# Softmax values held stationary, log decays per tile of 256 columns, one pass for the last tile, and gate and up past feature 512 transposed

## The chip, the cores and the metric

The kernel runs on all 8 cores of one Trainium2 chip. The metric is the device time of the slowest core in microseconds. A lower time is better.

## The reference, cut to what matters

One block: a softmax attention with a window, sinks and 16 meta tokens beside a chunked gated linear attention (GLA), an output projection, and a SwiGLU feed-forward network. D_MODEL is 1024, SEQ 2048, D_FF 2816, CHUNK 64.

```python
sq, sk, sv, gq, gk, gv, gg, glr = jnp.split(rms_norm(h, norm1_w) @ w_in, bounds, axis=-1)
# softmax part: each query chunk reads the meta chunk, the chunk before and its own
s = jnp.einsum('bnqhgd,bnkhd->bnhgqk', qb, keys) * scale
m = jnp.maximum(jnp.max(s, axis=-1), sink)
p = jnp.exp(s - m[..., None])
p = p / (jnp.sum(p, axis=-1) + jnp.exp(sink - m))[..., None]
swa_out = jnp.einsum('bnhgqk,bnkhd->bnqhgd', p, vals)
# GLA part, chunk by chunk
log_a = jax.nn.log_sigmoid(glr @ gla_gate_w2 + gla_gate_b) / 16
total = jnp.cumsum(log_a, axis=2)[:, :, -1]
kdec = kc * jnp.exp(total[:, :, None] - cum)
S = exp(total)[..., None] * S + kdec^T v ;  o = q^T S
mix = jnp.concatenate([swa_out, rms_norm(o) * silu(gg)], axis=-1) @ w_out
h = h + mix
hn2 = rms_norm(h, norm2_w)
h = h + (silu(hn2 @ w_gate) * (hn2 @ w_up)) @ w_down
```

## The kernel before

Each core owns two tiles of 128 tokens, and sums the keys' products of up to 14 tiles before its own (`prefix_sum`) to get its GLA state, plus one edge tile that holds the chunk before and the meta tokens. Nearly every product is made in three passes of operands split into a high and a low part in a 32-bit format that TensorE reads in one pass (`three_pass`); the projections of weights come as units of 128x1024 values, split by ScalarE (high) and VectorE (low), in a ring of slots. The softmax attention runs in four passes of four heads each, its steps laid between the key projections of the earlier tiles; the log decays of the earlier tiles are summed in groups of two tiles (512 columns) in one bank. Then come the prefix sums, the own state, the output projection and the feed-forward part. That one goes by blocks of 512 features: gate, the transposes of the block before, its down projection, up. Tokens are the stationary operand and weights the moving one for gate and up; so the hidden state has to be transposed before the down projection.

Of the kernel before, what the change touches and what calls it, by code (L numbers as in the profile page):

```python
# [13 lines left out]
P = 128  # L14
# [26 lines left out]
STACK = 3 * 32  # L41

# [5 lines left out]
C_ID, C_TRI, C_CHUNK, CONSTS = 0, P, 2 * P, 2 * P + 2  # L48

S_LATER, S_REST, S_ONES, S_ROW, S_MASK, S_W2 = 0, P, 2 * P, 3 * P, 3 * P + CH, 3 * P + CH + WIN  # L50
# [3 lines left out]
FW = [HALF] * (D_FF // HALF) + [D_FF % HALF]  # L54
FB = len(FW)
# [18 lines left out]
def unit_list():  # L74
# [6 lines left out]
    for kind, b, which in FFN:  # L81
        units += [((kind, b), i, 2 * HALF, 0, 0) for i in which]
# [23 lines left out]
def build(nc, x, xt, w, n1w, n2w, fw, gw, sinks, consts, setup, valid, out):  # L106
    with ExitStack() as mem:
# [9 lines left out]
        carry = alloc("carry", [P, 3 * P], F32R)  # L117
        later, rest, ones = (carry[:, i:i + P] for i in (S_LATER, S_REST, S_ONES))
# [6 lines left out]
        vld = alloc("vld", [P, TILES])  # L125
# [16 lines left out]
        xo_hi = alloc("xo_hi", [P, OWN + 1, D], F32R)  # L142
        xo_lo = alloc("xo_lo", [P, OWN + 1, D], F32R)
# [14 lines left out]
        values = alloc("values", [PREV, SLOTS, P])  # L158
# [16 lines left out]
        probs = alloc("probs", [P, 4, WIN])  # L175
        pt_own = alloc("pt_own", [CH, 4, P])
        pt_prev = alloc("pt_prev", [PREV, 4, P])
# [5 lines left out]
        denom = alloc("denom", [P, 2, 4])  # L183
# [8 lines left out]
        carry_sb = kk[:, 0, 0:3 * P]  # L192
# [6 lines left out]
        n2_hi, n2_lo, a_hi, a_lo = xo_hi, xo_lo, xt_hi, xt_lo  # L199
        mix_hi, mix_lo = x_hi, x_lo  # L200
        gate_s = o_sq = q_sb[:].rearrange("p (t a) n -> p t (a n)", t=OWN)

        bank = mem.enter_context(nc.psum_tensor("bank", [P, 8, HALF], F32))
        B_LOGIT, B_DECAY, B_SUM, B_PROJ = 0, 1, 2, 6
        B_SCORES, B_PTOWN, B_PTPREV = 2, 4, 5
        B_GV, B_GG, B_S0 = 0, 6, 6
        B_U, B_READ = 4, (6, 4)
        B_MIX = (2, 3, 6, 7)
        B_OUT, B_UP, B_GATE = 0, 4, 6

# [24 lines left out]
        decay_ready, dec_out, carried = sem("decay_ready"), sem("dec_out"), sem("carried")  # L235
# [3 lines left out]
        pt_ready, pt_own_out, pt_prev_out = sem("pt_ready"), sem("pt_own_out"), sem("pt_prev_out")  # L239
# [13 lines left out]
        gate_done, silu_done, up_done, mul_done = sem("gate_done"), sem("silu_done"), sem("up_done"), sem("mul_done")  # L253
        at2_ready, act_hi, act_lo = sem("at2_ready"), sem("act_hi"), sem("act_lo")
# [3 lines left out]
        def last_use(g, i):  # L258

            if g in ("q", "kvg", "gg"):  # L260
                return {"q": (q_done, OWN), "kvg": (kvg_done, OWN + 1), "gg": (gg_done, OWN)}[g] if i == 3 else None
            if g == "out":
                return (wo_done, OWN + (i - 3) // 2) if i in (5, 7) else None
            if g[0] in "GU" and i == 4 * FW[g[1]] // HALF - 1:
                return gate_done if g[0] == "G" else up_done, OWN * g[1] + OWN
            return None
# [205 lines left out]
        def split_x_lo(dve, i):  # L472
            dve.wait_ge(x_hi_ready, i + 1)
            nc.vector.tensor_tensor(x_slot(x_lo, i), x_in[:, (EDGE + 1 + i) % 2, :], x_slot(x_hi, i).bitcast(F32),
# [30 lines left out]
        def key_out(dve, n):  # L505
# [7 lines left out]
            else:  # L513
# [5 lines left out]
                else:  # L519
                    if i == 0:  # L520
                        dve.wait_ge(carry_set, 1)
                    if i >= 4:
                        dve.wait_ge(kd_hi_ready, i // 2 - 1)
# [1405 lines left out]
```

## Time and profile before

| | |
|---|---|
| device time, median of 3 runs | 420.55 us |
| span of the profiled execution, slowest core | 415.9 us (all cores 412.0 to 415.9) |
| TensorE matmul busy (PE) | 401.9 us, 97%, 2301 matmuls |
| VectorE busy (DVE) | 253.8 us, 61%, 372 instructions |
| ScalarE busy (ACT) | 223.0 us, 54%, 351 instructions |
| GpSimd busy (POOL) | 25.2 us, 6% |
| DMA traffic | 69.77 MB, mean 168 GB/s |
| chain that ended last, by engine | PE 90%, DMA 3% |
| mean granted TensorE clock, die 0 and die 1 | 0.996 and 0.990 |

The span runs from the first to the last instruction of one core; the device time holds some microseconds more around it. A matmul's duration in the trace is longer than the distance to the next start, since matmuls are pipelined, so costs on TensorE are read from start to start. In the chain's shares, an engine's share is the part of the span in which the work that ended last stood on it.

### The profile page before, as it was taken

What the parts mean: (1) busy time and instruction counts of PE and PEld (TensorE: products, weight loads), DVE (VectorE), ACT (ScalarE), POOL (GpSimd) and SP (SyncE); (2) the same over time, 40 slices, a digit from 0 to 9 for tenths busy, and PEclk for the clock granted to TensorE, in tenths of its full rate; (3) what the DMA queues carried; (4) which work ended last, traced back from release to release, by engine and by line L of the source; (5) the groups of instructions that cost most, each with busy time, mean ns of one, the idle gap of its engine ahead of it and who ended that gap; (6) DMA issues with size and microseconds to landing.
All of it is one profiled execution on the core that took longest, in us unless ns stands there. A gap on an engine that the chain in (4) does not pass through costs nothing.

```text
span 415.9 us, 5985 instructions; the slowest of 8 cores (412.0 to 415.9 us)
## 1 busy us (share of the span) xinstructions
PE 401.9 (97%) x2301; PEld 340.7 (82%) x2301; DVE 253.8 (61%) x372; ACT 223.0 (54%) x351; POOL 25.2 (6%) x48
## 2 busy tenths in 40 slices
PE   5989999999999999999999999999999999999993
PEld 2869989888998888889888888888888888889982
DVE  2674986666888765566868755455436445545515
ACT  3665777468678744755546645444444444434304
POOL 0000210000231200020200000000000000000001
PEclk9999999989999999999999999999999999999997
DMA  7979440734655265324642665555556555563002
GB/s 181 294 235 309 163 145 11 294 112 147 206 170 188 102 225 180 114 89 149 204 155 102 249 208 186 193 192 188 196 171 207 185 190 182 184 202 102 2 0 101
DMA packets 21770, 69.77 MB, mean 168 GB/s; under 512 B 2800, under 2 KB 4080, under 8 KB 21744
## 3 DMA queue, kind: packets, MB, share of 16 engines
q1 hardware_dynamic: 21024, 68.35, 49.5%
q10 hardware_dynamic: 720, 1.05, 1.2%
q8 instruction: 18, 0.29, 0.3%
q14 instruction: 8, 0.07, 0.1%
HBM read 68.35 MB, written 1.05 MB: 167 GB/s over the span
## 4 chain that ended last, share of the span: by engine, by line
PE 90%; DMA 3%; SPq 2%; issue 2%; DVE 1%; ACT 1%; POOLq 0%; POOL 0%; ACTq 0%; DVEq 0%
PE bank L333 27%; PE bank L334 26%; PE bank L335 26%; DMA stage<-in_w 3%; PE bank L1200 1%; PE bank L813 1%; PE bank L811 1%; PE bank L656 1%; SPq L446 1%; PE bank L674 1%; SPq L318 1%; PE bank L743 1%; PE bank L578 1%; PE bank L557 1%; PE bank L1147 0%
## 5 line engine op out<-in xcount | busy, mean ns | idle before, releaser
L310 DVE TENSOR_TENSOR w_lo<-stage,w_hi 128x1024 fp32r<-128x1024 f32 x48 | 58.8, 1224 | 49.0 <-ACT w_hi L301 48.6
L301 ACT ACTIVATE w_hi<-stage 128x1024 fp32r<-128x1024 f32 x48 | 51.0, 1062 | 62.4 <-PE bank L335 62.3
L333 PE MATMUL bank<-w_hi,xo_lo 128*128 128x512 f32 (+1 forms) x192 | 71.5, 372 | 4.9 <-DVE w_lo L328 3.0
L335 PE MATMUL bank<-w_hi,xo_hi 128*128 128x512 f32 (+1 forms) x192 | 70.6, 368 | 0.0
L334 PE MATMUL bank<-w_lo,xo_hi 128*128 128x512 f32 (+1 forms) x192 | 70.5, 367 | 0.0
L310 DVE TENSOR_TENSOR wkg_lo<-stage,wkg_hi 128x1024 fp32r<-128x1024 f32 x26 | 32.7, 1258 | 30.3 <-ACT wkg_hi L301 30.1
L333 PEld LDWEIGHTS bank<-w_hi,xo_lo 128*128 128x128 f32 x192 | 36.2, 188 | 12.2 <-DVE w_lo L328 4.1
L301 ACT ACTIVATE wkg_hi<-stage 128x1024 fp32r<-128x1024 f32 x26 | 27.6, 1060 | 26.9 <-PE bank L335 26.9
L335 PEld LDWEIGHTS bank<-w_hi,xo_hi 128*128 128x128 f32 x192 | 36.2, 188 | 6.1
L334 PEld LDWEIGHTS bank<-w_lo,xo_hi 128*128 128x128 f32 x192 | 36.2, 189 | 5.7
L333 PE MATMUL bank<-wkg_hi,xt_lo 128*128 128x272 f32 (+1 forms) x128 | 38.8, 303 | 0.0
L335 PE MATMUL bank<-wkg_hi,xt_hi 128*128 128x272 f32 (+1 forms) x128 | 38.6, 302 | 0.0
L334 PE MATMUL bank<-wkg_lo,xt_hi 128*128 128x272 f32 (+1 forms) x128 | 38.6, 302 | 0.0
L333 PE MATMUL bank<-wkg_hi,xo_lo 128*128 128x512 f32 (+1 forms) x96 | 35.4, 368 | 0.0
L334 PE MATMUL bank<-wkg_lo,xo_hi 128*128 128x512 f32 (+1 forms) x96 | 35.0, 364 | 0.0
L335 PE MATMUL bank<-wkg_hi,xo_hi 128*128 128x512 f32 (+1 forms) x96 | 34.9, 364 | 0.0
L333 PE MATMUL bank<-w_hi,xt_lo 128*128 128x512 f32 (+1 forms) x88 | 32.7, 372 | 0.0
L335 PE MATMUL bank<-w_hi,xt_hi 128*128 128x512 f32 (+1 forms) x88 | 32.6, 370 | 0.0
L334 PE MATMUL bank<-w_lo,xt_hi 128*128 128x512 f32 (+1 forms) x88 | 32.5, 370 | 0.0
L333 PE MATMUL bank<-x_hi,kd_lo 128*128 128x512 f32 x60 | 24.6, 410 | 0.5 <-issue 0.5
L333 PEld LDWEIGHTS bank<-wkg_hi,xt_lo 128*128 128x128 f32 x128 | 24.1, 188 | 1.0 <-issue 0.2
L334 PEld LDWEIGHTS bank<-wkg_lo,xt_hi 128*128 128x128 f32 x128 | 24.1, 188 | 0.8
(208 smaller groups left out, 739.6 us busy)
## 6 DMA issues: line engine op xcount, KB each, us to landing
stage<-in_w SPq DMA_DIRECT2D x86, 512.0 KB, 3.7
x_in<-in_x SPq DMA_DIRECT2D x16, 512.0 KB, 4.1
xt_in<-in_xt SPq DMA_DIRECT2D x14, 512.0 KB, 4.5
stage<-in_w ACTq DMA_DIRECT2D x4, 256.0 KB, 8.0
stage<-in_w SPq DMA_DIRECT2D x4, 256.0 KB, 9.4
x_own<-in_x SPq DMA_DIRECT2D x2, 512.0 KB, 9.7
out<-x_own SPq DMA_DIRECT2D x4, 256.0 KB, 2.2
stage<-in_w SPq DMA_DIRECT2D x2, 408.0 KB, 7.8
```

The source lines that it names most:

```text
L301: ins = nc.scalar.activation(hi, stage[n % STAGE][:, c], ACT.Copy)
L310: ins = nc.vector.tensor_tensor(lo, stage[n % STAGE][:, c], hi.bitcast(F32), ALU.subtract)
L318: eng.dma_start(stage[n][:, c], w[n][:, c]).then_inc(w_loaded[n] if j else first_w_in[n], 16)
L333: nc.tensor.matmul(o, a_l, b_h, start=first, stop=False)
L334: nc.tensor.matmul(o, a_h, b_l, start=False, stop=False)
L335: return nc.tensor.matmul(o, a_h, b_h, start=False, stop=last)
L446: sp.dma_start(xt_landing(t)[:, c], xt[t][:, c]).then_inc(first_in[(OWN + 1) * i + t], 16)
L557: ins = nc.tensor.transpose(bank[0:STACK, B_LOGIT, j * P:(j + 1) * P], glr[:, rank_slot(n), :], ident)
L578: ins = nc.tensor.matmul(bank[:, B_LOGIT, j * GK:(j + 1) * GK], rank_t[:, j * P:(j + 1) * P], w2[:], start=True, stop=True)
L656: nc.tensor.matmul(bank[:, B_DECAY, :], later, la[:], start=g == 0 and i == 0, stop=False, skip_group_check=True)
L674: nc.tensor.matmul(bank[:, B_DECAY, :], rest, la[:], start=False, stop=False, skip_group_check=True)
L743: ins = nc.tensor.matmul(o, q_sb[r, 2 * hs_ + j, c * CH:(c + 1) * CH], windows[r, c * PREV:c * PREV + WIN], start=c != 0, stop=True)
```

## The change

- The softmax probabilities are normalised before they are transposed (`normalise`), four transposes of 128 columns and one for the 16 meta columns per pass. The values are the stationary operand, and the probabilities the moving one, in matmuls of 256 columns, once per own tile; the result is already transposed, so the output projection reads it with no transpose of its own.
- The log decays are summed tile by tile in 256 columns (`decay_sum`, `tile_rest`), each tile with its own exponential, key product and split.
- The last prefix sum (the meta tokens) holds three copies of the meta rows with different high and low parts, so that one matmul for each output makes what three made.
- Gate and up past feature 512 hold the weights stationary: one matmul of the high weights with the high and low tokens (512 columns), and one of the low weights with the high tokens (256 columns), for each of 8 steps. The two halves are added by ScalarE and VectorE, and the hidden state is born transposed. The first 512 features stay as they were. The down projection follows four 128-feature blocks behind.
- The order of the attention's steps and of the smaller engines' work is changed to match.

```diff
+FC = D_FF // P
+WIDE_F = HALF // P
+SLOTS_A = 2 * D // (OWN * P)
+LAST_PAIR = (FC - 2, FC - 1)
 
 
 def ffn_order():
 
-    def whole(kind, b):
-        return (kind, b, list(range(FW[b] // P if kind == "D" else 4 * FW[b] // HALF)))
-    order = [whole("G", 0), whole("U", 0)]
-    for b in range(1, FB - 1):
-        order += [whole("G", b), whole("D", b - 1), whole("U", b)]
-    last = FB - 1
-    order += [whole("G", last), ("D", last - 1, [0, 1]), whole("U", last), ("D", last - 1, [2, 3]), whole("D", last)]
-    return order
+    order = [("G", "wide", i) for i in range(4)] + [("U", "wide", i) for i in range(4)]
+    for f in range(WIDE_F, FC):
+        order += [("G", f, 0), ("U", f, 0), ("D", f - WIDE_F, 0)]
+    return order + [("D", f, 0) for f in range(FC - WIDE_F, FC)]
 
...
 
-        def decay_sums(pe, g):
-
-            pe.wait_ge(la_lo_ready, g + 1)
-            if g == 0:
+        def half_of(i):
+            return A if i == PRE or i % 2 == 0 else Bq
+
+        def decay_sum(pe, i):
+
+            if i % 2 == 0:
+                pe.wait_ge(la_lo_ready, i // 2 + 1)
+            if i == 0:
                 pe.wait_ge(own_exp, 1)
                 pe.wait_ge(carry_set, 1)
-            for i, la in enumerate((la_hi, la_lo)):
-                nc.tensor.matmul(bank[:, B_DECAY, :], later, la[:], start=g == 0 and i == 0, stop=False,
-                                 skip_group_check=True)
-            for la in (la_hi, la_lo):
-                ins = nc.tensor.matmul(bank[:, B_DECAY, Bq], ones, la[:, A], start=False, stop=True,
+            if i % 2:
+                tile_rest(pe, i - 1)
+            for n, la in enumerate((la_hi, la_lo)):
+                ins = nc.tensor.matmul(bank[:, B_DECAY, A], later, la[:, half_of(i)], start=i == 0 and n == 0, stop=n == 1,
                                        skip_group_check=True)
             ins.then_inc(decay_ready, 1)
 
-        def decay_exp(act, g):
-            cols = slice(0, GK if g == GROUPS else 2 * GK)
-            act.wait_ge(decay_ready, g + 1)
-            if g == GROUPS:
-                act.wait_ge(kdec_ready, g)
-            nc.scalar.activation(gb[:, cols], bank[:, B_DECAY, cols], ACT.Exp).then_inc(dec_out, 1)
-
-        def decay_carry(pe, g):
-
-            pe.wait_ge(dec_out, g + 1)
+        def tile_rest(pe, i):
+
+            pe.wait_ge(dec_out, i + 1)
             for la in (la_hi, la_lo):
-                nc.tensor.matmul(bank[:, B_DECAY, :], rest, la[:], start=False, stop=False, skip_group_check=True)
-            for la in (la_hi, la_lo):
-                ins = nc.tensor.matmul(bank[:, B_DECAY, A], ones, la[:, Bq], start=False, stop=True,
+                ins = nc.tensor.matmul(bank[:, B_DECAY, A], rest, la[:, half_of(i)], start=False, stop=False,
                                        skip_group_check=True)
-            ins.then_inc(carried, 1)
+            if i % 2:
+                ins.then_inc(carried, 1)
 
         def edge_decay(pe):
 
             pe.wait_ge(edge_la, 1)
-            nc.tensor.matmul(bank[:, B_DECAY, A], tri, la_edge[:], start=False, stop=True,
+            nc.tensor.matmul(bank[:, B_DECAY, A], cst[:, C_EDGE:C_EDGE + P], la_edge[:], start=False, stop=True,
                              skip_group_check=True).then_inc(decay_ready, 1)
 
-        def group_keys(g):
-            return gk_own[:, EDGE, :] if g == GROUPS else kk[:, g % 2, :]
-
-        def key_decay(dve, g):
-            cols = slice(0, GK if g == GROUPS else 2 * GK)
-            dve.wait_ge(dec_out, g + 1)
-            nc.vector.tensor_tensor(group_keys(g), group_keys(g), gb[:, cols], ALU.mult).then_inc(kdec_ready, 1)
-
-        def key_hi(act, g):
-            cols = slice(0, GK if g == GROUPS else 2 * GK)
-            act.wait_ge(kdec_ready, g + 1)
-            if g > 0:
-                act.wait_ge(sum_done, 2 * g)
-            nc.scalar.activation(kd_hi[:, cols], group_keys(g), ACT.Copy).then_inc(kd_hi_ready, 1)
-
-        def key_lo(dve, g):
-            cols = slice(0, GK if g == GROUPS else 2 * GK)
-            dve.wait_ge(kd_hi_ready, g + 1)
-            nc.vector.tensor_tensor(kd_lo[:, cols], group_keys(g), kd_hi[:, cols].bitcast(F32),
-                                    ALU.subtract).then_inc(kd_lo_ready, 1)
+        def decay_exp(act, i):
+            act.wait_ge(decay_ready, i + 1)
+            if i == PRE:
+                act.wait_ge(kdec_ready, PRE)
+            nc.scalar.activation(gb[:, half_of(i)], bank[:, B_DECAY, A], ACT.Exp).then_inc(dec_out, 1)
+
+        def tile_keys(i):
+            return gk_own[:, EDGE, :] if i == PRE else kk[:, (i // 2) % 2, half_of(i)]
+
+        def key_decay(dve, i):
+            dve.wait_ge(dec_out, i + 1)
+            nc.vector.tensor_tensor(tile_keys(i), tile_keys(i), gb[:, half_of(i)], ALU.mult).then_inc(kdec_ready, 1)
+
+        def key_hi(act, i):
+            act.wait_ge(kdec_ready, i + 1)
+            if i > 1:
+                act.wait_ge(sum_done, i - 1)
+            nc.scalar.activation(kd_hi[:, half_of(i)], tile_keys(i), ACT.Copy).then_inc(kd_hi_ready, 1)
+
+        def key_lo(dve, i):
+            c = half_of(i)
+            dve.wait_ge(kd_hi_ready, i + 1)
+            if i == PRE:
+                dve.wait_ge(sum_done, PRE)
+                nc.vector.tensor_scalar(kd_lo[:, c], kd_hi[:, c].bitcast(F32), vld[:, V_HI:V_HI + 1], None,
+                                        ALU.mult).then_inc(edge_mix, 1)
+                dve.wait_ge(edge_mix, 1)
+                nc.vector.scalar_tensor_tensor(out=kd_lo[:, c], in0=tile_keys(i), scalar=vld[:, V_LO:V_LO + 1],
+                                               in1=kd_lo[:, c].bitcast(F32), op0=ALU.mult, op1=ALU.add).then_inc(kd_lo_ready, 1)
+                return
+            nc.vector.tensor_tensor(kd_lo[:, c], tile_keys(i), kd_hi[:, c].bitcast(F32), ALU.subtract).then_inc(kd_lo_ready, 1)
...
         def prefix_sum(pe, i, pairs=(0, 1)):
 
-            pe.wait_ge(kd_lo_ready, i // 2 + 1)
+            pe.wait_ge(kd_lo_ready, i + 1)
             pe.wait_ge(x_lo_ready, i + 1)
             if i == 0 and 0 in pairs:
-                pe.wait_ge(swa_out, 4)
                 pe.wait_ge(exp_done, 4)
-                pe.wait_ge(pt_prev_out, 4)
+            if i == 0 and 1 in pairs:
+                pe.wait_ge(swa_out, OWN)
+                pe.wait_ge(pt_out, 4)
             for p in pairs:
                 c = slice((i % 2) * GK + p * P, (i % 2) * GK + (p + 1) * P)
                 for half in range(2):
                     h = slice(half * HALF, (half + 1) * HALF)
-                    ins = three_pass(bank[:, B_SUM + 2 * p + half, :], kd_hi[:, c], kd_lo[:, c], x_slot(x_hi, i)[:, h],
-                                     x_slot(x_lo, i)[:, h], i == 0, i == PRE)
+                    o = bank[:, B_SUM + 2 * p + half, :]
+                    if i == PRE:
+                        ins = nc.tensor.matmul(o, kd_lo[:, c], x_slot(x_lo, i)[:, h], start=False, stop=True)
+                    else:
+                        ins = three_pass(o, kd_hi[:, c], kd_lo[:, c], x_slot(x_hi, i)[:, h], x_slot(x_lo, i)[:, h],
+                                         i == 0, False)
             if 1 in pairs:
...
 
-        def prob_transposes(pe, s):
-            pe.wait_ge(exp_done, s + 1)
-            if s == 0:
-                pe.wait_ge(q_sb_out, 2)
-            else:
-                pe.wait_ge(swa_out, s)
-                pe.wait_ge(pt_prev_out, s)
-            for i in range(4):
-                nc.tensor.transpose(bank[0:CH, B_PTOWN, i * P:(i + 1) * P], probs[:, i, PREV:WIN], ident)
-            for i in range(4):
-                ins = nc.tensor.transpose(bank[0:PREV, B_PTPREV, i * P:(i + 1) * P], probs[:, i, 0:PREV], ident)
-            ins.then_inc(pt_ready, 1)
-
-        def own_probs(act, s):
-            act.wait_ge(pt_ready, s + 1)
-            if s > 0:
-                act.wait_ge(pv_ready, s)
-            nc.scalar.activation(pt_own[:].rearrange("p i q -> p (i q)"), bank[0:CH, B_PTOWN, :],
-                                 ACT.Copy).then_inc(pt_own_out, 1)
-
-        def prev_probs(dve, s):
-            dve.wait_ge(pt_ready, s + 1)
-            if s > 0:
-                dve.wait_ge(pv_ready, s)
-            nc.vector.tensor_copy(pt_prev[:].rearrange("p i q -> p (i q)"), bank[0:PREV, B_PTPREV, :]).then_inc(pt_prev_out, 1)
-
-        def weighted_values(pe, s):
-            pe.wait_ge(pt_own_out, s + 1)
-            pe.wait_ge(pt_prev_out, s + 1)
-            if s == 0:
-                pe.wait_ge(values_out, 1)
-            for head in range(4):
-                v = slice((head // 2) * DH, (head // 2 + 1) * DH)
-                for own in range(2):
-                    for i in range(2):
-                        c = 2 * (s // 2) + i
-                        q = slice(i * CH, (i + 1) * CH)
-                        o = bank[q, B_PTOWN, head * DH:(head + 1) * DH]
-                        if own:
-                            ins = nc.tensor.matmul(o, pt_own[:, head, q], values[0:CH, c + 1, v], start=False, stop=True)
-                        else:
-                            nc.tensor.matmul(o, pt_prev[:, head, q], values[:, c, v], start=True, stop=False)
-            ins.then_inc(pv_ready, 1)
-
-        def attention_out(dve, s):
-            t, r = s // 2, s % 2
+        def normalise(dve, s):
+            r = s % 2
             dve.wait_ge(exp_done, s + 1)
             nc.vector.tensor_tensor(denom[:, r, :], rowsum[:, r, :], esink[:, r, :], ALU.add).then_inc(denom_ready, 1)
             dve.wait_ge(denom_ready, 2 * s + 1)
             nc.vector.reciprocal(rden[:, r, :], denom[:, r, :]).then_inc(denom_ready, 1)
             dve.wait_ge(denom_ready, 2 * s + 2)
-            dve.wait_ge(pv_ready, s + 1)
             if s == 0:
+                dve.wait_ge(zeros_set, 2)
+            else:
+                dve.wait_ge(pt_ready, s)
+            nc.vector.tensor_tensor(pn[:].rearrange("p h (a n) -> p h a n", a=2),
+                                    probs[:].rearrange("p h (a n) -> p h a n", a=2)[:, :, :, 0:CH],
+                                    rden[:, r, :].unsqueeze(2).unsqueeze(3).to_broadcast([P, 4, 2, CH]), ALU.mult)
+            nc.vector.tensor_tensor(pm[:].rearrange("p (j g) m -> p g j m", g=2)[:, :, :, 0:META],
+                                    probs[:, :, CH:PREV].rearrange("p (g j) m -> p g j m", g=2),
+                                    rden[:, r, :].rearrange("p (g j) -> p g j", g=2).unsqueeze(3).to_broadcast([P, 2, 2, META]),
+                                    ALU.mult).then_inc(pn_ready, 1)
+
+        def prob_transposes(pe, s):
+            pe.wait_ge(pn_ready, s + 1)
+            if s == 0:
+                pe.wait_ge(q_sb_out, 2)
+            else:
+                pe.wait_ge(pt_out, s)
+                if s % 2 == 0:
+                    pe.wait_ge(swa_out, s // 2)
+            for i in range(4):
+                nc.tensor.transpose(bank[:, B_PT, i * P:(i + 1) * P], pn[:, i, :], ident)
+            nc.tensor.transpose(bank[:, B_PTMETA, 0:P], pm[:].rearrange("p h m -> p (h m)"), ident).then_inc(pt_ready, 1)
+
+        def probs_out(act, s):
+            act.wait_ge(pt_ready, s + 1)
+            if s == 2:
+                act.wait_ge(pv_ready, 1)
+            nc.scalar.activation(pt[:].rearrange("p (g s n) -> p g s n", g=2, s=2)[:, :, s % 2, :],
+                                 bank[:, B_PT, :].rearrange("p (g n) -> p g n", g=2), ACT.Copy)
+            nc.scalar.activation(pt_meta[:, s % 2, :], bank[:, B_PTMETA, 0:P], ACT.Copy).then_inc(pt_out, 1)
+
+        def weighted_values(pe, t):
+            pe.wait_ge(pt_out, 2 * t + 2)
+            if t == 0:
+                pe.wait_ge(values_out, 1)
+            for j in range(2):
+                nc.tensor.matmul(bank[:, B_PT, :].rearrange("p (s j q) -> p s j q", s=2, j=2)[:, :, j, :], v_meta[:, j, :],
+                                 pt_meta[:], start=j == 0, stop=False, skip_group_check=True)
+            for i in range(2):
+                q = slice(i * CH, (i + 1) * CH)
+                for g in range(2):
+                    r = slice(g * DH, (g + 1) * DH)
+                    v = kvg_tok[:, t * HALF + P + g * DH:t * HALF + P + (g + 1) * DH] if i else v_even[:, t, r]
+                    p = pt[:, g * HALF:(g + 1) * HALF].rearrange("p (h q) -> p h q", q=P)[:, :, q]
+                    ins = nc.tensor.matmul(bank[r, B_PT, :].rearrange("p (h q) -> p h q", q=P)[:, :, q], v, p, start=False, stop=True,
+                                           skip_group_check=True)
+            ins.then_inc(pv_ready, 1)
+
+        def mixed_out(dve, t):
+            dve.wait_ge(pv_ready, t + 1)
+            if t == 0:
                 dve.wait_ge(qt_ready, 2)
-            o = mix_swa[:, t, :].rearrange("p (g s j d) -> p g s j d", g=2, s=2, j=2)[:, :, r, :, :]
-            nc.vector.tensor_tensor(o, bank[:, B_PTOWN, 0:4 * DH].rearrange("p (g j d) -> p g j d", g=2, j=2),
...
-        def mix_transposes(pe, i):
-
-            if i == 0:
-                pe.wait_ge(at_lo_ready, 4)
-            elif i >= 2:
-                pe.wait_ge(gla_out, i - 1)
-                pe.wait_ge(o_out_act, i - 1)
-                pe.wait_ge(o_out_dve, i - 1)
-            for k, t in [(2 * i + k, t) for k in range(2) for t in range(OWN)] if i < 2 else [(k, i - 2) for k in range(4, KT)]:
-                o = mix_at(k, t) - i * HALF
-                src = mix_swa if k < 4 else gv_sb
-                ins = nc.tensor.transpose(bank[:, B_MIX[i], o:o + P], src[:, t, (k % 4) * P:(k % 4 + 1) * P], ident)
+        def mix_transposes(pe, t):
+
+            pe.wait_ge(gla_out, t + 1)
+            pe.wait_ge(o_out_act, t + 1)
+            pe.wait_ge(o_out_dve, t + 1)
+            for k in range(4):
+                ins = nc.tensor.transpose(bank[:, B_MIX[t], k * P:(k + 1) * P], gv_sb[:, t, k * P:(k + 1) * P], ident)
             ins.then_inc(mt_ready, 1)
 
...
+        def turned_unit(pe, kind, f):
+
+            hi, lo = unit_ready(pe, (kind, f), 0)
+            b, n = turn_bank(kind, f), f - WIDE_F
+            if n < 2:
+                if n == 0:
+                    pe.wait_ge(silu_done, OWN)
+                else:
+                    pe.wait_ge(act_lo, 2)
+            else:
+                pe.wait_ge(gate_sum if kind == "G" else up_sum, n - 1)
+            for k in range(KT):
+                c = slice(k * P, (k + 1) * P)
+                nc.tensor.matmul(bank[:, b, :], hi[:, c], xo[:, :, 0:OWN, c], start=k == 0, stop=False)
+                ins = nc.tensor.matmul(bank[:, b, TOK], lo[:, c], xo_hi[:, 0:OWN, c], start=False, stop=k == KT - 1)
+            ins.then_inc(gate_done if kind == "G" else up_done, 1)
+
+        def gate_first(act, f):
+            n = f - WIDE_F
+            act.wait_ge(gate_done, OWN + n + 1)
+            if n < 2:
+                act.wait_ge(mul_done, OWN)
+            else:
+                act.wait_ge(mul_done, OWN + n - 1)
+            nc.scalar.activation(gate_t[:, n % 2, :], bank[:, turn_bank("G", f), REST], ACT.Copy).then_inc(gate_rest, 1)
+
+        def gate_add(dve, f):
+            n = f - WIDE_F
+            dve.wait_ge(gate_rest, n + 1)
+            nc.vector.tensor_tensor(gate_t[:, n % 2, :], bank[:, turn_bank("G", f), TOK], gate_t[:, n % 2, :],
+                                    ALU.add).then_inc(gate_sum, 1)
+
+        def gate_turned(act, f):
+            n = f - WIDE_F
+            act.wait_ge(gate_sum, n + 1)
+            nc.scalar.activation(gate_t[:, n % 2, :], gate_t[:, n % 2, :], ACT.Silu).then_inc(gate_act_done, 1)
+
+        def up_first(act, f):
+            n = f - WIDE_F
+            act.wait_ge(up_done, OWN + n + 1)
+            if n >= 2:
+                act.wait_ge(act_lo, 2 + n - 1)
+            nc.scalar.activation(up_t[:, n % 2, :], bank[:, turn_bank("U", f), REST], ACT.Copy).then_inc(up_rest, 1)
+
+        def up_mul(dve, f):
+            n = f - WIDE_F
+            dve.wait_ge(up_rest, n + 1)
+            nc.vector.tensor_tensor(up_t[:, n % 2, :], bank[:, turn_bank("U", f), TOK], up_t[:, n % 2, :],
+                                    ALU.add).then_inc(up_sum, 1)
+            dve.wait_ge(up_sum, n + 1)
+            dve.wait_ge(gate_act_done, n + 1)
+            nc.vector.tensor_tensor(up_t[:, n % 2, :], up_t[:, n % 2, :], gate_t[:, n % 2, :], ALU.mult).then_inc(mul_done, 1)
+
+        def a_slot(f):
+            return slice((f % SLOTS_A) * OWN * P, (f % SLOTS_A + 1) * OWN * P)
+
+        def turned_hi(act, f):
+            n = f - WIDE_F
+            act.wait_ge(mul_done, OWN + n + 1)
+            if f >= SLOTS_A:
+                act.wait_ge(*released[(("D", f - SLOTS_A), 0)])
+            nc.scalar.activation(a_hi[:, a_slot(f)], up_t[:, n % 2, :], ACT.Copy).then_inc(act_hi, 1)
+
+        def turned_lo(dve, f):
+            n = f - WIDE_F
+            dve.wait_ge(act_hi, 2 + n + 1)
+            nc.vector.tensor_tensor(a_lo[:, a_slot(f)], up_t[:, n % 2, :], a_hi[:, a_slot(f)].bitcast(F32),
+                                    ALU.subtract).then_inc(act_lo, 1)
...
                 scores(pe, 1)
+                keys_of(4)
                 prob_transposes(pe, 0)
-                keys_of(4)
+                own_decays(pe)
                 scores(pe, 2)
-                weighted_values(pe, 0)
-                own_decays(pe)
+                key_proj(pe, 5, 0)
+                rank_transpose(pe, 1)
                 prob_transposes(pe, 1)
-                key_proj(pe, 5, 0)
-                weighted_values(pe, 1)
-                scores(pe, 3)
-                rank_transpose(pe, 1)
-                prob_transposes(pe, 2)
                 key_proj(pe, 5, 1)
                 logits(pe, 1)
-                keys_of(6)
-                weighted_values(pe, 2)
-                decay_sums(pe, 0)
-                keys_of(7)
+                key_proj(pe, 6, 0)
+                scores(pe, 3)
+                weighted_values(pe, 0)
+                key_proj(pe, 6, 1)
+                prob_transposes(pe, 2)
+                key_proj(pe, 7, 0)
                 prob_transposes(pe, 3)
-                decay_carry(pe, 0)
-                weighted_values(pe, 3)
-                rank_transpose(pe, 2)
+                decay_sum(pe, 0)
+                key_proj(pe, 7, 1)
+                decay_sum(pe, 1)
+                weighted_values(pe, 1)
 
...
+                for f in range(WIDE_F, FC):
+                    turned_unit(pe, "G", f)
+                    if f == WIDE_F:
+                        hidden_transposes(pe)
+                    turned_unit(pe, "U", f)
+                    for t in range(OWN):
+                        ins = down_unit(pe, f - WIDE_F, t)
+                    ins.then_inc(unit_used, 1)
+                for f in range(FC - WIDE_F, FC - 2):
+                    for t in range(OWN):
+                        ins = down_unit(pe, f, t)
+                    ins.then_inc(unit_used, 1)
+                for t in range(OWN):
+                    for half in range(2):
+                        for f in LAST_PAIR:
+                            ins = down_unit(pe, f, t, (half,))
+                        ins.then_inc(down_done, 1)
```

## Rows read from the trace of the kernel before

**Rows 1.** Busy time of each engine in one stretch of the feed-forward part, core 4.
```profile
340.00:380.00 40.00, 40.00 (x184) 33.27 (x183) 20.58 (x20) 17.03 (x19) 0.00 (x0) 1.00 0.57 190
```
The columns of rows 1 are: stretch in us, its length, then busy us (instructions) of PE, PEld, DVE, ACT and POOL, the granted TensorE clock as a share of full speed, the DMA share and GB/s.

**Rows 2.** Timeline of PE near the feed-forward part's end: start us, duration, instructions.
```profile
379.41 0.39 PE L335 MATMUL bank<-w_hi,xo_hi 128*128 128x512 f32 x1
379.64 0.28 PE L333 MATMUL bank<-w_hi,xo_lo 128*128 128x256 f32 x1
...
382.51 1.03 PE L1200 MATMUL bank<-cst,kk 128*128 128x128 f32 x8
383.30 0.36 PE L333 MATMUL bank<-w_hi,xo_lo 128*128 128x256 f32 x1
```

**Rows 3.** Timeline of PE, weighted values (L813, L811) and a group's first decay sums.
```profile
72.69 0.34 PE L813 MATMUL bank<-values,pt_prev 80*64 80x64 f32 x4
...
74.80 0.51 PE L656 MATMUL bank<-la_hi,carry 128*128 128x512 f32 x1
...
75.60 0.29 PE L333 MATMUL bank<-wkg_hi,xt_lo 128*128 128x272 f32 x1
```

More of the change, by code:

```diff
@@ L263, in last_use @@
                 return (wo_done, OWN + (i - 3) // 2) if i in (5, 7) else None
-            if g[0] in "GU" and i == 4 * FW[g[1]] // HALF - 1:
-                return gate_done if g[0] == "G" else up_done, OWN * g[1] + OWN
+            if g[0] in "GU" and g[1] == "wide":
+                return (gate_done if g[0] == "G" else up_done, OWN) if i == 3 else None
+            if g[0] in "GU":
+                return gate_done if g[0] == "G" else up_done, OWN + g[1] - WIDE_F + 1
             return None
@@ L1191, in hidden_banks, with gate_silu, gate_mul @@
-        def hidden_banks(b):
-            return sum(FW[c] // (2 * P) for c in range(b))
-        def hidden_transposes(pe, b):
-            pe.wait_ge(mul_done, OWN * b + OWN)
-            for f in range(FW[b] // P):
+        def gate_silu(act, t):
+            act.wait_ge(gate_done, t + 1)
+            nc.scalar.activation(gate_s[:, t, :], bank[:, B_GATE + t, :], ACT.Silu).then_inc(silu_done, 1)
+        def gate_mul(dve, t):
+            dve.wait_ge(up_done, t + 1)
+            dve.wait_ge(silu_done, t + 1)
+            nc.vector.tensor_tensor(a_f[:, t, :], bank[:, B_UP + t, :], gate_s[:, t, :], ALU.mult).then_inc(mul_done, 1)
@@ L1198, in hidden_transposes @@
+        def hidden_transposes(pe):
+            pe.wait_ge(mul_done, OWN)
+            for f in range(WIDE_F):
                 for t in range(OWN):
@@ new lines, in _ @@
+                for i in range(4):
+                    pe.wait_ge(n2_lo_ready, 1 + i // 2)
+                    if i == 3:
+                        norm2_transposes(pe, 1)
+                    ins = hidden_unit(pe, "G", i, 0)
+                ins.then_inc(gate_done, 1)
+                for i in range(4):
+                    pe.wait_ge(n2_lo_ready, 3 + i // 2)
+                    ins = hidden_unit(pe, "G", i, 1)
+                    ins.then_inc(gate_done if i == 3 else unit_used, 1)
+                for i in range(4):
+                    for t in range(OWN):
+                        ins = hidden_unit(pe, "U", i, t)
+                        if i == 3:
+                            ins.then_inc(up_done, 1)
+                    if i < 3:
+                        ins.then_inc(unit_used, 1)
@@ L1500, in _ @@
+                for t in range(OWN):
+                    for half in range(2):
+                        for f in LAST_PAIR:
+                            ins = down_unit(pe, f, t, (half,))
+                        ins.then_inc(down_done, 1)
             @block.scalar
@@ L1862, in pack @@
         return v[k0 * P:(k0 + count) * P].reshape(count, P, -1).transpose(1, 0, 2).reshape(P, -1)
+    heads = [h for j in range(4) for h in (j, 4 + j)]
+    w_mix = np.concatenate([w_out[h * DH:(h + 1) * DH] for h in heads] + [w_out[HALF:]])
     w = np.zeros((len(UNITS), P, 2 * HALF), w_in.dtype)
@@ L1910 @@
             tiles[EDGE, 0:CH] = x[start - CH:start]
-        tiles[EDGE, CH:PREV] = meta
+        for copy in range(COPIES):
+            tiles[EDGE, CH + copy * META:CH + (copy + 1) * META] = meta
         valid[:, 0:OWN] = 1
-        valid[CH:PREV, EDGE] = 1
+        valid[CH:CH + COPIES * META, EDGE] = 1
+        valid[CH:PREV, [V_HI, V_HI_X]] = 1
+        valid[PREV:PREV + META, [V_LO, V_HI_X]] = 1
+        valid[PREV:PREV + META, V_HI] = -1
+        valid[PREV + META:CH + COPIES * META, [V_HI, V_LO_X]] = 1
+        valid[PREV + META:CH + COPIES * META, V_HI_X] = -1
         for j in range(core * OWN):
```

402 lines of the change are left out of this document (200 added, 202 removed).

## The prediction

> TensorE bounds the kernel wherever the change acts: in the late feed-forward stretch it is busy 40.00 of 40 us, while VectorE is busy 20.58 and ScalarE 17.03 us [rows 1]. What leaves its queue should leave the end time, as long as the smaller engines keep up.
>
> Gate and up keep their columns. Before, features past 512 take 384 matmuls of 512 columns and 96 of 256; after, 288 of each. A 512-column matmul starts every 0.23 us, a 256-column one every 0.12 us (24 in 2.87 us) [rows 2], so this costs 1.2 us more. In return 36 of 44 transposes of the hidden state go: eight take 0.79 us and the resumption about 0.1 us [rows 2], together 4 us. Net: 3 us less.
>
> Attention: the weighted values take 2.1 us per pass, four passes, 8.4 us [rows 3]. Sixty-four columns cost 0.066 us there, so twelve matmuls of 256 columns should cost 3 us, 5 us if fewer run side by side: 4 us less. Twelve of 32 probability transposes and eight of mix vanish at 0.1 us each: 2 us less. The first half of a group's decay sums takes 0.8 us [rows 3], some 0.7 us at the plain pace, twice in each of seven groups; only 256-column matmuls are left, 0.96 us a group: 3 us less. The last tile's sum drops eight 512-column matmuls: 1.8 us less.
>
> The sum is about 14 us less. I give back 1 to 2 us for new waits around the first decay sums, where each tile now sends its exponential and key split through ScalarE and VectorE separately.
>
> The strongest way to the other side: the transposed form reads the moving tokens in four runs of 128 columns; if that slows 288 matmuls from 0.23 to 0.30 us, it adds 20 us and the kernel ends near 427 us.
>
> I predict 407.5 us, range 403 to 413, with chances 0.77 for faster by over 2%, 0.19 for within 2%, 0.04 for slower by over 2%.

## The result, and the profile after

The changed kernel takes 0.993 of the time before, with a 95% interval of 0.991 to 0.996: about 2.8 us less than 420.5 us. That is faster by less than 2%, where 407.5 us was forecast. The ratios, here and below, leave out executions in which one die ran at a lower clock, and the times beside them are medians of all executions (here 416.7 against 420.5 us).

The page of the changed kernel, slowest core (busy us, share of the span, instructions), and the view of its cores:

```profile
span 413.7 us, 6060 instructions; the slowest of 8 cores (406.1 to 413.7 us)
PE 394.8 (95%) x2229; PEld 332.8 (80%) x2229; DVE 271.5 (66%) x444; ACT 237.2 (57%) x422; POOL 29.1 (7%) x50
...
PE 64%; DVE 10%; DMA 9%; ACT 6%; issue 5%; SPq 3%; POOL 2%; POOLq 0%; ACTq 0%; DVEq 0%
```
```profile
core 0: 406.1 us, clock 0.997
core 1: 413.7 us, clock 0.991
...
core 4: 412.6 us, clock 0.993
```

TensorE has 7 us less to do, but its share of the chain that ended last fell from 90% to 64%, and VectorE, ScalarE and DMA came in: TensorE now waits. The cores also stand 7.6 us apart (3.9 before), and the slowest one is the time.

Read from the timelines of TensorE, start to start, the program falls into six stages. Each number is the median of 8 cores in one profiled execution, with the range in brackets; the start is TensorE's first matmul:

| stage on TensorE | before | after | difference |
|---|---|---|---|
| start to the first transpose of keys | 41.6 (39.6-43.1) | 42.1 (40.1-43.5) | +0.5 |
| from there (attention) to the first key product | 38.8 | 32.9 | -5.9 |
| from there (the loop of prefix sums, seven turns) to the last tile's sum | 93.8 (92.8-95.0) | 98.6 (95.3-100.0) | +4.8 |
| from there to the output projection | 19.3 | 17.3 | -2.0 |
| output projection | 25.3 | 25.3 | 0.0 |
| feed-forward part | 186.6 | 186.9 | +0.3 |

The +4.8 us of the loop is that of one execution of each kernel, and the cores differ in it. The shortest loops took 92.8 us before and 95.3 us after. In two other executions with the same loop (those of the two feed-forward runs below) the medians were 95.9 and 95.7 us, and the shortest again 95.2 us. So about 2.5 us of the loss return every time, and the rest differs from core to core.

**Attention.** Timeline of TensorE, core 4, the two weighted-value steps and the first decay sums, which answer to [rows 3]:

```profile
65.13 1.13 PE L847 MATMUL bank<-pt_meta,v_meta 128*128 128x256 f32 x4
66.19 0.65 PE L855 MATMUL bank<-pt,v_even 128*64 128x256 f32 x4
66.67 0.60 PE L855 MATMUL bank<-pt,kvg_tok 128*64 128x256 f32 x4
...
72.35 0.39 PE L682 MATMUL bank<-la_hi,carry 128*128 128x256 f32 x1
72.57 0.28 PE L682 MATMUL bank<-la_lo,carry 128*128 128x256 f32 x1
72.69 0.29 PE L346 MATMUL bank<-wkg_hi,xt_lo 128*128 128x272 f32 x1
```

A step takes about 2.0 us (to 67.20 us, where the next projection starts) and there are two of them, where four took 2.1 us each. A tile's first sum takes 0.34 us here (0.24 at full pace), where a group's took 0.80 us.

**The loop.** What TensorE waited for in the loop (line, releaser: total us, times, longest), core 4 of the changed kernel, then core 1 before:

```profile
PE bank L346 <- DVE glr L552: 2.4, 5, 0.7
PE bank L682 <- DVE la_lo L664: 2.0, 1, 2.0
PE bank L346 <- DVE kd_lo L731: 0.9, 2, 0.6
```
```profile
PE bank L333 <- issue: 0.5, 1, 0.5
```

The wait on `glr` returns in five turns. `glr` is the second write of `key_out`, which frees the bank that the next key projection writes. Taken from one rank transpose to the next, a steady turn lasts 13.85 us after and 13.4 to 13.5 us before, though it has 0.44 us less work.

How early `glr` is written shows why. Core 1 before (the write, then the projection that needs the bank), and core 0 after:

```profile
116.77 0.26 DVE L532 TENSOR_SCALAR glr<-bank,rstd 128x48 f32<-128x48 f32 x1
118.08 0.29 PE L333 MATMUL bank<-wkg_hi,xt_lo 128*128 128x272 f32 x1
```
```profile
111.98 0.26 DVE L552 TENSOR_SCALAR glr<-bank,rstd 128x48 f32<-128x48 f32 x1
112.39 0.36 PE L346 MATMUL bank<-wkg_hi,xt_lo 128*128 128x272 f32 x1 [0.52 <-DVE glr L552]
```

Before, the write had ended 1.05 us ahead of its reader; after, the reader waits for it. From the rank transposes to the end of the write it took 8.7 us before (from 108.31 us) and 8.6 us after (from 103.64 us), so this chain did not get longer. The reader stood 9.8 us behind the transposes before; after, it would stand 8.1 us behind them without its wait.

**Feed-forward.** The stretch of [rows 1] after (same columns), and the timeline of the transposed form, core 4, with the eight transposes that answer to [rows 2] in core 1:

```profile
340.00:380.00 40.00, 40.00 (x211) 34.05 (x211) 24.55 (x35) 20.70 (x35) 0.00 (x0) 1.00 0.65 194
```
```profile
247.56 0.39 PE L1276 MATMUL bank<-xo,w_hi 128*128 128x512 f32 x1
247.79 0.28 PE L1277 MATMUL bank<-xo,w_lo 128*128 128x256 f32 x1
247.91 0.39 PE L1276 MATMUL bank<-xo,w_hi 128*128 128x512 f32 x1
248.14 0.28 PE L1277 MATMUL bank<-xo,w_lo 128*128 128x256 f32 x1
249.27 0.47 PE L346 MATMUL bank<-wkg_hi,xt_lo 128*128 128x512 f32 x1 [0.85 <-issue]
```
```profile
245.75 1.03 PE L1240 MATMUL bank<-cst,kk 128*128 128x128 f32 x8
246.54 0.48 PE L1276 MATMUL bank<-xo,w_hi 128*128 128x512 f32 x1
```

TensorE is as full as before, and a pair of 512 and 256 columns starts every 0.35 us. The last row of the second fence is new: the first down projection waits 0.85 us for the hidden state's low part. Summed start to start on core 0, the features past 512 cost 99.2 us before and 101.5 us after, without that wait. Transposes fell from 5.3 to 1.8 us, the new wait adds 1.0 us, and the down projections 0.4 us: +2.3 - 3.5 + 1.0 + 0.4 is the +0.3 of the table, within rounding.

### The profile page after: what moved, and what is told of

It reads as the page before. It is cut to its first block, busy times and chain, and to the rows that moved or that the text cites. A ratio compares the mean times of both kernels' runs of the same rounds, so it can differ in the third digit from the quotient of the medians.

```text
span 413.7 us, 6060 instructions; the slowest of 8 cores (406.1 to 413.7 us)
## 1 busy us (share of the span) xinstructions
PE 394.8 (95%) x2229; PEld 332.8 (80%) x2229; DVE 271.5 (66%) x444; ACT 237.2 (57%) x422; POOL 29.1 (7%) x50
## 3 DMA queue, kind: packets, MB, share of 16 engines
q10 hardware_dynamic: 720, 1.05, 0.9%
HBM read 68.35 MB, written 1.05 MB: 168 GB/s over the span
## 4 chain that ended last, share of the span: by engine, by line
PE 64%; DVE 10%; DMA 9%; ACT 6%; issue 5%; SPq 3%; POOL 2%; POOLq 0%; ACTq 0%; DVEq 0%
PE bank L1276 16%; PE bank L346 12%; PE bank L347 12%; PE bank L348 12%; PE bank L1277 8%; DMA x_own<-in_x 3%; DMA stage<-in_w 3%; DMA xt_in<-in_xt 2%; DMA x_in<-in_x 1%; ACT xt_hi L448 1%; DVE x_lo L494 1%; ACT state L432 1%; POOL rstd L438 1%; DVE kk L548 1%; POOL ms L436 1%
## 5 line engine op out<-in xcount | busy, mean ns | idle before, releaser
L323 DVE TENSOR_TENSOR w_lo<-stage,w_hi 128x1024 fp32r<-128x1024 f32 x48 | 58.7, 1222 | 38.8 <-ACT w_hi L314 38.5
L1276 PE MATMUL bank<-xo,w_hi 128*128 128x512 f32 x216 | 77.2, 399 | 0.0
L1277 PE MATMUL bank<-xo,w_lo 128*128 128x256 f32 x216 | 60.6, 281 | 0.0
L1276 PEld LDWEIGHTS bank<-xo,w_hi 128*128 128x128 f32 x216 | 40.6, 188 | 9.9
L346 PE MATMUL bank<-w_hi,xo 128*128 128x512 f32 (+1 forms) x96 | 38.3, 399 | 5.1 <-DVE glr L552 2.6
L1277 PEld LDWEIGHTS bank<-xo,w_lo 128*128 128x128 f32 x216 | 40.8, 189 | 0.4
L347 PE MATMUL bank<-w_lo,xo 128*128 128x512 f32 (+1 forms) x96 | 37.4, 389 | 0.0
L348 PE MATMUL bank<-w_hi,xo 128*128 128x512 f32 (+1 forms) x96 | 37.2, 388 | 0.0
L348 PEld LDWEIGHTS bank<-wkg_hi,xt_hi 128*128 128x128 f32 x156 | 29.3, 188 | 1.8
L1276 PE MATMUL bank<-xo,wkg_hi 128*128 128x512 f32 x72 | 25.7, 397 | 0.0
L348 PE MATMUL bank<-x_hi,kd_hi 128*128 128x512 f32 x56 | 21.9, 391 | 0.0
L347 PE MATMUL bank<-x_lo,kd_hi 128*128 128x512 f32 x56 | 21.9, 391 | 0.0
```

Source lines behind the costliest of these rows:

```text
L323: ins = nc.vector.tensor_tensor(lo, stage[n % STAGE][:, c], hi.bitcast(F32), ALU.subtract)
L346: nc.tensor.matmul(o, a_l, b_h, start=first, stop=False)
L347: nc.tensor.matmul(o, a_h, b_l, start=False, stop=False)
L348: return nc.tensor.matmul(o, a_h, b_h, start=False, stop=last)
L1276: nc.tensor.matmul(bank[:, b, :], hi[:, c], xo[:, :, 0:OWN, c], start=k == 0, stop=False)
L1277: ins = nc.tensor.matmul(bank[:, b, TOK], lo[:, c], xo_hi[:, 0:OWN, c], start=False, stop=k == KT - 1)
```

## Why does a turn of the loop take longer? Two theories

Theory A: the change moved the rank transposes of the next group behind the first half of the prefix sum, and the logits behind the second half, and what hangs on them comes too late. Rival B: each tile now has its own exponential, product and split, and that work as such overloads the small engines. The timeline of the changed kernel, core 0, one turn, shows both in one place:

```profile
101.99 0.28 PE L682 MATMUL bank<-la_lo,carry 128*128 128x256 f32 x1
102.77 0.36 ACT L705 ACTIVATE gb<-bank 128x256 f32<-128x256 f32 x1
103.16 0.42 DVE L712 TENSOR_TENSOR kk<-kk,gb 128x256 f32<-128x256 f32 x1 [0.44 <-ACT gb L705]
103.61 0.42 ACT L718 ACTIVATE kd_hi<-kk 128x256 fp32r<-128x256 f32 x1 [0.49 <-DVE kk L712]
103.64 0.38 PE L577 MATMUL bank<-cst,glr 128*96 128x128 f32 x2
104.06 0.43 DVE L731 TENSOR_TENSOR kd_lo<-kk,kd_hi 128x256 fp32r<-128x256 f32 x1 [0.48 <-ACT kd_hi L718]
104.52 0.42 DVE L589 TENSOR_TENSOR rank_t<-bank,rank_t 16x256 fp32r<-16x256 f32 x1
105.23 0.40 PE L598 MATMUL bank<-w,rank_t 96*128 96x256 f32 x2
```

The rank transposes (L577) stand 1.5 us into the turn, and the rank copy and VectorE's rank rest (L589) come behind the second tile's high and low split (L718, L731) in their queues. That split hangs on the sum at 101.99 by four handings over.

### Order of the chain put back

```diff
 for g in range(GROUPS - 1):
-    prefix_sum(pe, 2 * g, (0,))
     rank_transpose(pe, g + 2)
-    prefix_sum(pe, 2 * g, (1,))
+    prefix_sum(pe, 2 * g, (0,))
     logits(pe, g + 2)
+    prefix_sum(pe, 2 * g, (1,))
...
     key_decay(dve, 2 * g + 2)
-    key_lo(dve, 2 * g + 2)
     if g + 2 < GROUPS:
         key_out(dve, tile_no(g + 2, 1))
+    key_lo(dve, 2 * g + 2)
```

> The changed kernel, with the next group's rank transposes put back ahead of the first prefix sums, its logits back between their halves, and on VectorE the second key output back ahead of the low key split; decays stay per tile. Theory A (the rank transposes were moved 1.4 us later in each turn of TensorE's queue, and everything that hangs on them, down to the key output that frees the projection's bank, comes too late): the 0.66 us gap ahead of each turn's second key projection goes, at the price of at most 0.3 us at the first prefix sum, and the first turn's wait of 0.7 to 2 us shrinks; from the first key product to the last tile's sum (median 98.6 us now, 93.8 before) it takes 93 to 95 us, and the kernel 411 to 413.5 us. Rival B (the per-tile exponentials and splits overload ScalarE and VectorE): the stage stays above 97 us and the kernel above 415 us, and gaps only move to another place.

Measured: 0.994 of before (0.991 to 0.997), 416.5 us, the same as the change. The loop takes 96.2 us (94.2 to 99.9), and a steady turn 13.92 us. The waits of TensorE in the loop, core 4:

```profile
PE bank L598 <- DVE rank_t L589: 1.9, 4, 0.6
```

The gap left the key projection and came back at the logits, at the same size. Theory A alone is not the cause: of the forecasts the stage missed 93 to 95 us and the time missed 411 to 413.5. Where the gap went names the next theory. The timeline of core 4 in one turn:

```profile
88.31 0.38 PE L577 MATMUL bank<-cst,glr 128*96 128x128 f32 x2
...
89.38 0.42 ACT L718 ACTIVATE kd_hi<-kk 128x256 fp32r<-128x256 f32 x1 [0.49 <-DVE kk L712]
89.71 0.36 ACT L583 ACTIVATE rank_t<-bank 96x256 fp32r<-96x256 f32 x1
```

The transposes ended at 88.69 us, and ScalarE copied them (L583) only at 89.71, right behind the high split of the second tile.

### The same order of the chain, in the kernel before

The rank transposes and logits of the kernel before are placed as in the changed one; its decays stay in groups of two tiles.

```diff
 for g in range(GROUPS - 1):
     prefix_sum(pe, 2 * g, (0,))
-    logits(pe, g + 2)
+    rank_transpose(pe, g + 2)
     prefix_sum(pe, 2 * g, (1,))
+    logits(pe, g + 2)
     prefix_sum(pe, 2 * g + 1)
...
-        rank_transpose(pe, g + 3)
```

> The kernel before, with only the order of the rank transposes and logits taken from the changed one: the transposes behind the first half of the prefix sum, the logits behind the second; decays stay in groups of two tiles. Theory A: the key output had 1.1 us of slack before its reader, and comes about 1.5 us later, so each turn gains a gap of 0.3 to 0.6 us, the stage from the first key product to the last tile's sum grows from 93.8 to 95.5 to 98 us, and the kernel is 1.5 to 4 us slower than before. Rival B (it is the per-tile work that costs): the kernel stays within 0.7 us of before.

Measured: 1.017 (1.011 to 1.023), 426.4 us against 418.6. The loop takes 101.2 us in place of 93.8, a turn 15.0 to 15.3 us. The waits in the loop, slowest core:

```profile
PE bank L333 <- DVE kd_lo L704: 4.4, 4, 1.2
PE bank L333 <- DVE glr L532: 1.1, 4, 0.3
```

The order alone costs 7.4 us in the loop. That is more than the 1.7 to 4.2 us expected: most of TensorE's wait on this core (4.4 of the 5.5 us shown) is for the low key split ahead of the first key product, which the expectation had not priced. How the delay reaches that split was not followed. Rival B, by which this should have cost nothing, falls as a full account.

### The second tile's split behind the next chain

Theory C: the ring runs through the second tile's sum, exponential, product, split, then rank rest, logits, gates, log decay and key output. To the order put back above, this run adds:

```diff
 @@ ScalarE, after rank_copy(act, g + 2) and the split of the next tile
+if g > 0:
+    key_hi(act, 2 * g + 1)
...
 decay_exp(act, 2 * g + 3)
-key_hi(act, 2 * g + 3)
+if g == GROUPS - 2:
+    key_hi(act, 2 * g + 3)
 @@ VectorE
 rank_rest(dve, g + 2)
+if g > 0:
+    key_decay(dve, 2 * g + 1)
+    key_lo(dve, 2 * g + 1)
...
-key_decay(dve, 2 * g + 3)
-key_lo(dve, 2 * g + 3)
+if g == GROUPS - 2:
+    key_decay(dve, 2 * g + 3)
+    key_lo(dve, 2 * g + 3)
```

> The first run's kernel (rank transposes and logits early), and now on ScalarE and VectorE the key product and split of each group's second tile (about 2.5 us of handing to and fro) stand behind the next group's rank copy and rank rest, not ahead of them. Theory C (the turn is a ring: sums of the second tile, exponential, key product, high and low split, rank rest, logits, gates, log decay, key output, next key projection, and the split of the second tile stands in it): the 0.62 us gap at the logits goes, a turn falls from 13.9 to about 13.1 to 13.3 us, the stage from the first key product to the last tile's sum is 91.5 to 93.5 us on the cores whose loads come in time (94.2 with the order of the first run, 95.3 in the changed kernel), the kernel 410 to 414 us. Rival B (the work of ScalarE and VectorE as such is the bound, not its place): the gap moves again and the stage stays at 94 us or more on every core.

Measured: 0.991 (0.987 to 0.995), 414.8 us, just above the 410 to 414 expected. The loop takes 91.6, 91.9 and 92.7 us on the three cores whose loads came in time, where 95.3 us was the least in the changed kernel, and the shortest turns take 13.1 to 13.2 us. On the others it takes 94.2 to 97.7 us. Waits of TensorE in the loop, then VectorE's timeline in one turn, both core 2:

```profile
PE bank L577 <- DVE glr L552: 0.2, 1, 0.2
```
```profile
103.09 0.42 DVE L589 TENSOR_TENSOR rank_t<-bank,rank_t 16x256 fp32r<-16x256 f32 x1 [0.60 <-ACT rank_t L583]
103.54 0.42 DVE L712 TENSOR_TENSOR kk<-kk,gb 128x256 f32<-128x256 f32 x1
104.45 0.42 DVE L731 TENSOR_TENSOR kd_lo<-kk,kd_hi 128x256 fp32r<-128x256 f32 x1 [0.48 <-ACT kd_hi L718]
```

With the same instructions on the same engines, only in another order, the gap that came back in every turn is gone. So the place of the work was the cost, not its amount: theory C stands and B falls. The whole kernel gained little over the change, because its slowest cores were slow for another reason.

### Token tiles of half the size

Theory D: the slow cores' loop is longer because token tiles land late. The worst case is core 4 of the changed kernel. ScalarE's timeline, and SyncE's with the issue of that tile, which landed 12.1 us later:

```profile
85.58 1.06 ACT L432 ACTIVATE state<-x_in 128x1024 f32<-128x1024 f32 x1 [2.54 <-DMA x_in<-in_x]
```
```profile
73.50 0.33 SPq L419 DMA_DIRECT2D x_in<-in_x  x1
```

It was issued last in a burst with weights. Meanwhile the attention stage had become 6 us shorter: on core 4 the first key product followed the issue by 3.1 us, and by 6.5 us in the kernel before. That was tile 7, for which two cores waited. For tile 8 six of eight waited, 0.9 to 2.3 us. In the kernel before ScalarE waited for tile 8 on all eight cores too, 0.9 to 1.7 us, but TensorE had no wait at the first turn's decay sums; after, it waits there 0.2 to 2.0 us on six cores. ScalarE's wait alone does not give the loss: core 3 waited longest for tile 8, 2.3 us, and its loop took 95.9 us. In this run every tile from 8 on is loaded in half; tile 7 stays whole, with less traffic behind it:

```diff
+if m >= 8:
+    sp.dma_start(x_in[:, m % 2, 0:HALF], src[:, 0:HALF]).then_inc(x_loaded[m % 2], 16)
+    return
```

> The changed kernel with only the first 512 of 1024 columns of each token tile loaded from the tile of index 8 on, so that half of those tiles' products is made of stale values; all counts and waits are unchanged, and the load of a tile is 256 KB in place of 512 KB. Theory D (what makes the slow cores' loop 98 to 100 us, where 95.3 is the least, is token tiles that land late, in a ring with no slack left): the cores come together at 95 to 96 us, ScalarE hardly waits for token tiles, the 0.66 us gap per turn stays, and the kernel takes 411 to 413.5 us. If the spread has another source, the slowest cores stay above 98 us and the kernel above 415 us.

Measured: 0.990 (0.987 to 0.992). The ratio rests on two executions of 413.8 and 414.0 us, just above the 411 to 413.5 expected; their slowest cores span 411.8 and 411.9 us, where four executions of the change have 413.1 to 415.4. The loop takes 95.2 to 96.6 us on all eight cores (95.3 to 100.0 in the change), at the same steady turn of 13.85 us. The waits in the loop, core 6, which was the slowest in it:

```profile
PE bank L346 <- DVE glr L556: 3.0, 5, 0.8
PE bank L686 <- DVE la_lo L668: 0.8, 1, 0.8
PE bank L346 <- DVE kd_lo L735: 0.2, 1, 0.2
```

For tile 8 one core waited, 0.6 us; for tile 7 one, 1.2 us. Theory D stands, and the two costs are separate: the ring's gap stayed, the spread went. Part of the spread is the clock. Each of the five cores over 97 us in the change has one stretch in its loop at a lower granted clock, as 0.57 over the 4 us from 88 us on core 2, which costs about 1.7 us (0.43 of 4 us), and the other three have none. With half-size tiles no core has one in its loop. The spread also differs from one execution to the next: in the change and in the two runs below, which leave its loop as it is, 10 of 24 cores took over 97 us in the loop, and here none of eight.

### The feed-forward part

The form of the kernel before, gate and up with the tokens stationary in blocks of 512 features, was put into the changed kernel:

```diff
-for f in range(WIDE_F, FC):
-    order += [("G", f, 0), ("U", f, 0), ("D", f - WIDE_F, 0)]
...
+for b in range(1, FB - 1):
+    order += [whole("G", b), whole("D", b - 1), whole("U", b)]
...
```

> The changed kernel with the feed-forward part of the kernel before. If the feed-forward part brought nothing, as the two traces say (186.6 and 186.9 us), the kernel takes what the changed one takes within 1 us, and the stage 186.6 us. If it brought the 3 us of the forecast and something else took them, the kernel is 2 to 3 us slower than the changed one.

Measured: 0.992 (0.987 to 0.996), 417.5 us, stage 186.6 us. The transposed feed-forward part is worth nothing. The interval is wide (2 us each way); the stage's 186.5 to 186.7 against 186.9 us on all eight cores is the sharper number.

The second run lets the transposed form read its moving tokens as one contiguous run of columns; it multiplies other tokens than the reference does:

```diff
-nc.tensor.matmul(bank[:, b, :], hi[:, c], xo[:, :, 0:OWN, c], start=k == 0, stop=False)
-ins = nc.tensor.matmul(bank[:, b, TOK], lo[:, c], xo_hi[:, 0:OWN, c], start=False, stop=k == KT - 1)
+nc.tensor.matmul(bank[:, b, :], hi[:, c], xo_hi[:, k % 2, 0:HALF], start=k == 0, stop=False)
+ins = nc.tensor.matmul(bank[:, b, TOK], lo[:, c], xo_hi[:, k % 2, 0:OWN * P], start=False, stop=k == KT - 1)
```

> The changed kernel, with the transposed gate and up reading their moving operand as one contiguous run of 512 (or 256) columns; this multiplies the wrong tokens, so the hidden state past feature 512 is not the reference's; counts, shapes and waits are unchanged. If the four runs of 128 columns cost the pace, a gate and an up of one 128-feature block, 5.64 us now for 32 matmuls, fall to 5.55 us, and the feed-forward stage from 186.9 to about 185.2 us. If the pace is that of alternating 512 and 256 columns whatever the layout, both stay within 0.2 us.

Measured in one execution of 417.2 us: stage 186.9 us on all cores; a 512-column matmul of the transposed form starts the next one 0.236 us later, in both kernels. The four runs of 128 columns cost nothing.

## Why the prediction was wrong

The forecast was 407.5 us, a gain of about 13; the gain was 2.8 us. **The main cause is the loop of prefix sums, seven turns in which the keys' products of the earlier tiles are summed: by the forecast it gets about 2.6 us shorter (six of the seven groups' decay sums lie in it, 0.44 us each), and it got 4.8 us longer (93.8 to 98.6 us, median of the cores), an error of about 7 us.** Of the 4.8 us, about 2.5 came in every execution (the shortest loop went from 92.8 to 95.3 us), and the rest came from cores whose token tiles landed late and whose clock fell after the wait.

- *"TensorE bounds the kernel wherever the change acts", and what leaves its queue should leave the end time, "as long as the smaller engines keep up":* this is the step that failed. The rows behind it were of the feed-forward part; none was of the loop, and the condition was priced at 1 to 2 us, at one place. TensorE was 97% busy before, but in the loop the chain through the small engines had only about 1.0 us of slack per turn: on one core the key output was done at 117.03 us and its reader came at 118.08. The change put the rank transposes and logits later in TensorE's queue, and it put the second tile's handings over (sum, exponential on ScalarE, key product on VectorE, high split on ScalarE, low split on VectorE) ahead of the next rank step. A turn rose from 13.4 to 13.85 us while its matmuls shrank by 0.44 us. With the transposes and logits put back and the second tile's split moved behind the next rank step, same instructions, the shortest turns took 13.1 to 13.2 us and the shortest loop 91.6 us. With the transposes, the logits and the second key output put back and the split left in its place, the gap only moved to the logits, and a turn took 13.92 us: that order alone was not enough, and no run moved the split alone. In the kernel before, the late order alone made the loop 7.4 us longer. The Trainium skill ("PSUM — Partial Sum Buffer", section "Engine vs sequencer instructions") says that the queues of ScalarE and VectorE are strictly first in, first out. The traces agree: with the transposes put back early, they had ended at 88.69 us, and ScalarE's copy of them started at 89.71, when the split ahead of it was going out.
- *"I give back 1 to 2 us for new waits around the first decay sums":* the right kind of loss, but a wait of one time was priced where the queue has the same wait in each turn. And nothing was put down for loads. The attention stage ended 6 us earlier, the loads of the first turn did not, and cores whose token tiles landed late took 98 to 100 us for the loop where 95.3 was the least. Of this, about 1.7 us on each of those five cores is a stretch at the lower clock. With half-size token tiles all cores took 95.2 to 96.6 us. The Trainium skill ("HBM Reference", section "Specifications (TRN2)") says that two cores share one domain's bandwidth; no run here shows which cores shared, only that they differed: one moved 405 GB/s from 72 to 76 us, another 252.
- *Attention, 4 us from the values and 1.2 us from probability transposes:* right. The weighted values fell from 8.4 to 4.0 us, and the stage by 5.9 us, one decay sum's saving included.
- *The last tile's sum, 1.8 us, and the mix transposes, 0.8 us:* both matmul savings came (2.85 to 0.91 us for the sum), and a new wait of 0.8 us ahead of the sum's transposes took part back: 2.0 us in all.
- *Decay sums, 3 us:* the work did fall, by 0.44 us a turn, as computed. It left TensorE's queue and turned into waiting.
- *Feed-forward, 3 us less:* it came out 0.3 us longer. The transposes gave 3.5 us of the 4 forecast; the 576 matmuls of the new form cost 2.3 us more where 1.2 was put down (the rounded paces of the forecast, 0.23 and 0.12 us, give 1.0), as the 512-column ones, each paired with one of 256, start the next 0.236 us later; the first down projection got a wait of 1.0 us, and the down projections 0.4 us. With the old form put back in the changed kernel the stage took 186.6 us.
- *The other side, four runs of 128 columns slowing TensorE to 0.30 us and 427 us in all:* it did not happen. With one contiguous run the 512-column matmul kept its 0.236 us.

What stays open: with the chain's order put back, the split behind it, and loads in time, the loop still took 91.6 us, where 92.8 less six times 0.44 is 90.2. Gaps of 0.2 to 0.4 us per turn ahead of the rank transposes are some of it; the rest was not taken apart. No run joined that order with the half-size token tiles, so what both together give is not shown. The start of the kernel differed by 0.5 us in the median, within the 3.5 us by which cores differ there, and was not explained.

## What to carry to other kernels

A busy share of 97% does not say how much slack the ring of small engines behind TensorE has: before work is taken out of one turn of a loop, follow one result around the turn, and measure how long before its reader it is ready. In first-in-first-out queues a step that is split in two must not put its second half ahead of the next turn's first link. And a stage made shorter reaches its successor's loads earlier, so either the loads move too, or the gain stops there on the slowest core, which is the time.

## What was not expected of the hardware

A wait of TensorE cost more than itself where the clock fell after it. On core 1 of the changed kernel TensorE waited 2.58 us for `glr` up to 149.43 us. Its next matmuls came 0.23 us apart, and from 150.49 us on 0.43 us apart; the windows view (its last three columns are the granted clock, the DMA share and GB/s) gives a granted clock of 0.57 from 150 to 154 us, that is mostly the lower of the two levels, 1.2 in place of 2.4 GHz:

```profile
150.00:154.00 4.00, 4.00 (x12) 3.18 (x11) 0.43 (x1) 0.16 (x1) 0.00 (x0) 0.57 1.01 360
```

The twelve matmuls of the output gate's projection there took 4.44 us, and 2.85 us on core 2, which waited 0.70 us: the slow clock added 1.6 us to a wait of 2.6 us.

Shorter waits had it too, on some cores. Core 2 waited 0.7 and 0.8 us in its first turn, and its granted clock was 0.57 from 88 to 92 us; core 1 had the same two waits there and kept 1.00. In the kernel before, the four cores whose loop took 94.4 to 95.0 us each have one such stretch in the first turn (0.61 from 84 to 88 us on core 4), and the four at 92.8 to 93.3 us have none: most of the spread before was the clock.
